# Mixture-of-experts combine: weights applied in the copy out of PSUM, rows added to x1 in DRAM by an accumulating indirect store

## What was changed

- ScalarE's copy of an item's result out of PSUM scales each row by its routing weight. A third set of small products on TensorE (`is_w`) makes the table of weights (`slot_w`).
- The indirect store adds into `xs` (x1) in DRAM instead of writing to `ys`. A store waits for the landing of the one before it, since a token's two rows lie in different items; the first waits for x1's own store.
- At the end x2 is read from `xs` in four loads, squared, and normalised; the reads of `ys` and the two weighted additions are gone, as is the early load of `x_back`. The table of ScalarE's square root is loaded ahead.
- Row lists come straight from token numbers, so that empty slots fall beyond the bound of the indirect transfers; the tiles `spread`, `slot_of`, `half_of`, `filled`, `past` and `value` and their steps go. The weights are worked out ahead of the table `tab`.
- `w_hi` and `w_lo` of one ring slot now lie side by side, so the first half of the third expert's w1 and w3 is loaded two mixer products earlier. In the last mixer stage the logits of a pair of tiles go between the two products of the next one.
- The first item starts on each half of its rows as it is ready, and doesn't look up its buffer. The load of `gfin` moves to SyncE; two products that only kept TensorE busy (`WARM_ROWS`) go.

```diff
-        w_hi = [at(f"w_hi{s}", [P, 2, K, P], F32R, R0 + 16 * KB + 8 * KB * s) for s in range(2)]
-        w_lo = [at(f"w_lo{s}", [P, 2, K, P], F32R, R0 + 32 * KB + 8 * KB * s) for s in range(2)]
+        w_hi = [at(f"w_hi{s}", [P, 2, K, P], F32R, R0 + 16 * KB + 16 * KB * s) for s in range(2)]
+        w_lo = [at(f"w_lo{s}", [P, 2, K, P], F32R, R0 + 24 * KB + 16 * KB * s) for s in range(2)]
...
             sp.wait_ge(S["w_lo_ready"], PEND)
             load2(1, 1)
+            sp.wait_ge(S["mm_done"], 2 * PEND - 2)
+            load13(2, 2, 0)
             sp.wait_ge(S["x1_ready"], K // 2)
             store_x(0)
             sp.wait_ge(S["mm_done"], 2 * PEND)
-            load13(2, 2)
+            load13(2, 2, 1)
             sp.wait_ge(S["x1_ready"], K)
...
             sp.wait_ge(S["x_stored"], 32 * TT)
-            for k in range(K // 2):
-                sp.dma_start(ew13[3][0][:, k, :, :], w13[3, :, k]).then_inc(w13_ld[3][0], 16)
-            sp.wait_ge(S["rows_stored"], 16 * TT)
-            load13(3, 3, 1)
+            for h in range(2):
+                if h:
+                    sp.wait_ge(S["rows_stored"], 16 * TT)
+                for k in range(K // 2):
+                    sp.dma_start(ew13[3][h][:, k, :, :], w13[3, :, h * K // 2 + k]).then_inc(w13_ld[3][h], 16)
...
-            sp.dma_start(x_back[:, :, :], xs.rearrange("(t p) d -> p t d", p=P)).then_inc(S["x_back_ld"], 16)
+            sp.dma_start(gfin_sb[:, :], gfin.partition_broadcast(P)).then_inc(S["gfin_ld"], 16)
 
 
             sp.wait_ge(S["all_stored"], 1)
             for t in range(TT):
-                sp.dma_start(got[0][t][:, :], ys[t * P:(t + 1) * P, :]).then_inc(gathered[t], 16)
+                sp.dma_start(x_back[:, t, :], xs[t * P:(t + 1) * P, :]).then_inc(gathered[t], 16)
             for t in range(TT):
...
                     pe.wait_ge(S["x1T_ready"], 2 * q - 2)
                 tile(mm[s][0], s, 0, m_hi, m_lo, S["m_lo_ready"] if q == 0 else None)
-                tile(mm[s][1], s, 1, m_hi, m_lo)
                 if q:
                     for m in (2 * q - 2, 2 * q - 1):
                         logits(m)
                         to_tokens(m)
+                tile(mm[s][1], s, 1, m_hi, m_lo)
             for m in (K - 2, K - 1):
                 logits(m)
...
                 for a in range(2 * TT):
                     for j in range(2):
                         last = nc.tensor.matmul(mm[1][1][j * SLOTS:(j + 1) * SLOTS, s * RUNS:(s + 1) * RUNS],
-                                                is_q[:, a, at_s], is_item[:, a, :],
+                                                is_q[:, a, at_s], is_x[:, a, :],
                                                 start=(a == 0), stop=(a == 2 * TT - 1))
             last.then_inc(S["rows_ps"], 1)
-
-
-            for _ in range(WARM_ROWS):
-                nc.tensor.matmul(mm[0][1][:, :], ident, cst[:, 0:T], start=True, stop=True)
+            pe.wait_ge(S["found_ready"], 2)
+            for s in range(2):
+                at_s = slice(s * SLOTS, (s + 1) * SLOTS)
+                for a in range(2 * TT):
+                    for j in range(2):
+                        last = nc.tensor.matmul(mm[0][1][j * SLOTS:(j + 1) * SLOTS, s * RUNS:(s + 1) * RUNS],
+                                                is_q[:, a, at_s], is_w[:, a, :],
+                                                start=(a == 0), stop=(a == 2 * TT - 1))
+            last.then_inc(S["rows_ps"], 1)
+
+
...
                 for k in range(K):
                     last = nc.tensor.transpose(tr[k // 4][:, k % 4, :], xg[:, k * P:(k + 1) * P], ident)
+                    if k == 3:
+                        last.then_inc(S["xgT_half"], 1)
...
-            def up(s, w, before, turn):
+            def up(s, w, before, turn, first=False):
 
 
                 for k in range(K):
+                    if first and k % 4 == 0:
+                        pe.wait_ge(S["first_rows"], k // 4 + 1)
                     for j in range(2):
                         last = nc.tensor.matmul(mm[s][0][j * SLOTS:(j + 1) * SLOTS, :], xgT[:, k, s * SLOTS:(s + 1) * SLOTS],
                                                 ew13[w][k // 4][:, k % 4, j, :], start=(k == 0), stop=(k == K - 1))
...
             rows_T()
-            pe.wait_ge(S["xgT_ready"], 1)
-            up_item(0, 0, None)
+            pe.wait_ge(w13_ld[0][0], FIRST)
+            up(0, 0, None, FIRST, True)
...
-            def copy_y(n, s, stored):
+            def copy_y(n, s, stored, i):
 
                 if stored is not None:
                     act.wait_ge(y_st[s], stored)
                 act.wait_ge(S["y_ps"], n + 2)
-                A(ey[s][:, :], mm[s][1][:, :], ACT.Copy).then_inc(S["y_copied"], 1)
+                A(ey[s][:, :], mm[s][1][:, :], ACT.Copy, scale=slot_w[:, s, ds(i, 1)]).then_inc(S["y_copied"], 1)
 
             up_sigmoid(0, 0)
+            act.wait_ge(S["rows_ready"], 3)
             for n in range(2):
                 copy_T(n, n)
                 up_sigmoid(n + 1, 1 - n)
-                copy_y(n, n, None)
+                copy_y(n, n, None, 0)
             last_pair = act.value_load(tab[0:1, T_N + 1:T_N + 2], min_val=PAIRS_MIN - 1, max_val=ITEMS // 2 - 1)
             with act.Fori(1, last_pair) as i:
                 for s in range(2):
                     copy_T(2 * i + s, s)
...
+
+            A(small[:, 3:4], eps_ln, ACT.Sqrt)
             for t in range(TT):
-                act.dma_start(got[1][t][:, :], ys[T + t * P:T + (t + 1) * P, :]).then_inc(gathered[t], 16)
-            for t in range(TT):
-                act.wait_ge(S["both_added"], t + 1)
+                act.wait_ge(gathered[t], 16)
                 A(junk[:, :], x_back[:, t, :], ACT.Square, accum_out=sum_sq[:, t:t + 1]).then_inc(S["ss_ready"], 1)
                 act.wait_ge(S["ss_ready"], t + 1)
...
-            def store(i, s):
+            def store(i, s, before):
+
 
                 n = 2 * i + s
+                pool.wait_ge(*before)
                 pool.wait_ge(S["y_rows"], n + 1)
                 pool.wait_ge(S["y_copied"], n + 1)
                 pool.sem_inc(S["y_store"], 1)
                 nc.gpsimd.indirect_dma_start(
-                    ys_halves, bass.IndirectOffsetOnAxis(ap=item_rows[s][:, :], axis=0), ey[s][:, :], None,
-                    bounds_check=4 * T - 1, oob_is_err=False).then_inc(y_st[s], 16)
+                    xs_halves, bass.IndirectOffsetOnAxis(ap=item_rows[s][:, :], axis=0), ey[s][:, :], None,
+                    bounds_check=2 * T - 1, oob_is_err=False, compute_op=ALU.add).then_inc(y_st[s], 16)
...
             fetch_pair(0 + 2)
-            store(0, 0)
-            store(0, 1)
+            store(0, 0, (S["x_stored"], 32 * TT))
+            store(0, 1, (y_st[0], 16))
             with pool.Fori(1, pairs) as i:
                 store_rows(i, 0, 16 * i)
                 store_rows(i, 1, 16 * i)
                 fetch_pair(i + 2)
-                store(i, 0)
-                store(i, 1)
+                store(i, 0, (y_st[1], 16 * i))
+                store(i, 1, (y_st[0], 16 * i + 16))
             stored = pool.snap(pairs * 16)
...
             for q in range(4):
                 for j in range(2):
+                    if q and j:
+                        for m in (2 * q - 2, 2 * q - 1):
+                            dve.wait_ge(S["x1_ps"], m + 1)
+                            V.tensor_copy(x_tok[:, :, m * P:(m + 1) * P], tr[m % 2][:, :, :]).then_inc(S["x1_ready"], 1)
                     m = 2 * q + j
                     dve.wait_ge(S["mm_done"], 2 * PW + m + 1)
                     TTo(x1T[:, m, :], mm[q % 2][j][:, :], x1T[:, m, :], ALU.add).then_inc(S["x1T_ready"], 1)
-                if q:
-                    for m in (2 * q - 2, 2 * q - 1):
-                        dve.wait_ge(S["x1_ps"], m + 1)
-                        V.tensor_copy(x_tok[:, :, m * P:(m + 1) * P], tr[m % 2][:, :, :]).then_inc(S["x1_ready"], 1)
...
-            step(TTo(value8, cst[:, C_TOK:C_TOK + 8], pos8, ALU.subtract))
             step(TTo(is_item[:, :, :], over(cst[:, C_ITEM:C_ITEM + RUNS], [P, 8, RUNS], 1), over(item8, [P, 8, RUNS], 2),
                      ALU.is_equal))
-            step(TTo(is_item[:, :, :], is_item[:, :, :], over(value8, [P, 8, RUNS], 2), ALU.mult))
+            from_token = [P, TT, RUNS]
+            for k in range(2):
+                at_k = slice(k * TT, (k + 1) * TT)
+                last = TTo(is_x[:, at_k, :], is_item[:, at_k, :],
+                           over(cst[:, C_TOK + TT:C_TOK + 2 * TT], from_token, 2), ALU.mult)
+            step(last)
             step(TTo(is_q[:, :, :], over(to_128[:, :], [P, 8, P], 1), over(q8, [P, 8, P], 2),
                      ALU.is_equal))
             dve.sem_inc(S["found_ready"], 1)
 
             owner = scr[:, :].rearrange("p (i e) -> p i e", e=E)
             step(TTo(owner, over(iend, [P, ITEMS, E], 1), over(cst[:, C_ITEM:C_ITEM + ITEMS], [P, ITEMS, E], 2), ALU.is_le))
-            dve.wait_ge(S["slots_ready"], 4)
```

(117 more changed lines are left out.)

## What the kernel has to compute

```python
x1 = x + mixer_block(x, ...)                 # large products, gates, convolutions
hf = rms_norm(x1, norm_ffn)
g_idx = argmax(hf @ w_group + b_group)       # one of 4 groups, weight g_p
top_logit, top_idx = top_k(expert logits inside the group, 2)
top_w = softmax(top_logit) * g_p
# each expert e on the rows sent to it (1,024 token-expert pairs in all)
y_row = (silu(xe @ w1[e]) * (xe @ w3[e])) @ w2[e]
x2 = x1 + segment_sum(y_row * top_w, token)
out = rms_norm(x2, norm_final)
```

## Where the time went without the edit

| | |
|---|---|
| device time, median of 3 runs (lowest to highest) | 1185.64 us (1185.52 to 1188.31) |
| the profiled execution: its time, its span | 1187.78 us, 1186.0 us |
| busy: TensorE, VectorE, ScalarE, GpSimd | 92%, 38%, 24%, 35% |
| moved, mean over the span | 287.99 MB, 243 GB/s |
| indirect stores `ys<-ey`: count, median to landing | 36, 8.4 us |
| loads of expert weights `ew<-in_w` of 2,048 KB: count, median to landing | 94, 29.4 us |

### One profiled run, no edit

One profiled execution on the slowest core, in us unless ns is written; L12 is line 12 of the kernel. 1 busy time (PEld: TensorE's weight loads), 2 busy tenths in 40 slices (PEclk: granted clock), 3 DMA queues, 4 the chain that ended last, 5 costly groups with the idle time before them and its releaser, 6 DMA issues.

```text
span 1186.0 us, 14613 instructions
## 1 busy us (share of the span) xinstructions
PE 1094.6 (92%) x4914; PEld 682.9 (58%) x4915; DVE 450.1 (38%) x703; ACT 287.6 (24%) x366; POOL 409.6 (35%) x382
## 2 busy tenths in 40 slices
PE   7999999999999999999999579997999997798890
PEld 5888888888788888888886323332333332232230
DVE  5999999544365235522212611100010110011005
ACT  6323332213454234423221301110111110010012
POOL 5454576456684355464451001110111111111110
PEclk8999999999999999999999679998999998899995
DMA  6223212221332233323347959999999999999966
GB/s 229 92 86 107 106 72 106 106 103 74 107 112 101 71 142 107 106 80 106 106 197 334 385 223 425 426 425 428 426 429 424 427 427 428 427 428 426 413 262 234
DMA packets 34879, 287.99 MB, mean 243 GB/s; under 512 B 6736, under 2 KB 6880, under 8 KB 15776
## 3 DMA queue, kind: packets, MB, share of 16 engines
q1 hardware_dynamic: 27824, 273.13, 56.9%
q0 software_dynamic: 6448, 12.36, 2.8%
q10 hardware_dynamic: 576, 2.10, 0.5%
HBM read 283.36 MB, written 15.73 MB: 252 GB/s over the span
## 4 chain that ended last, share of the span: by engine, by line
PE 74%; DMA 16%; issue 3%; POOL 3%; DVE 2%; ACT 1%; SPq 0%; POOLq 0%; DVEq 0%; ACTq 0%
PE mm L396 15%; PE mm L395 15%; PE mm L397 15%; PE mm L610 15%; DMA ew<-in_w 14%; PE mm L622 9%; POOL w_lo L922 2%; PE tr L595 1%; POOL sqv_sum L964 1%; DMA xg<-hs,row_x 1%; PE st L602 1%; PE st L521 1%; DVE x_back L1480 1%; DMA xt<-in_xT 1%; DMA got<-ys 1%
## 5 line engine op out<-in xcount | busy, mean ns | idle before, releaser
L922 POOL TENSOR_TENSOR w_lo<-w_raw,w_hi 128x512 fp32r<-128x512 f32 x216 | 281.9, 1336 | 240.6 <-ACT w_hi L686 240.6
L610 PE MATMUL mm<-ew,xgT 128*64 128x512 f32 x1152 | 263.6, 600 | 4.8 <-issue 4.6
L395 PE MATMUL mm<-h_hi,w_hi 128*128 128x512 f32 x576 | 225.5, 392 | 0.0
L396 PE MATMUL mm<-h_lo,w_hi 128*128 128x512 f32 x576 | 224.4, 390 | 0.0
L397 PE MATMUL mm<-h_hi,w_lo 128*128 128x512 f32 x576 | 224.4, 390 | 0.0
L622 PE MATMUL mm<-ew,eactT 128*64 128x512 f32 x576 | 143.8, 646 | 30.4 <-DMA ew<-in_w 29.5
L610 PEld LDWEIGHTS mm<-ew,xgT 128*64 128x64 f32 x1152 | 79.8, 138 | 159.0 <-issue 158.9
L1468 DVE TENSOR_TENSOR eup<-mm,esig 128x256 f32<-128x256 f32 x36 | 15.3, 425 | 402.7 <-ACT esig L871 402.7
L1156 DVE SCALAR_TENSOR_TENSOR tr<-zb_pad,par,tr 128x512 f32<-128x512 f32 x232 | 154.8, 755 | 0.0
L686 ACT ACTIVATE w_hi<-w_raw 128x2048 fp32r<-128x2048 f32 x54 | 103.2, 1911 | 112.3 <-PE mm L397 109.3
L395 PEld LDWEIGHTS mm<-h_hi,w_hi 128*128 128x128 f32 x576 | 108.2, 188 | 23.5 <-issue 0.7
(11 more groups left out here) (265 smaller groups left out, 1181.6 us busy)
## 6 DMA issues: line engine op xcount, KB each, us to landing
ew<-in_w SPq DMA_DIRECT2D x94, 2048.0 KB, 29.4
w_raw<-in_stream SPq DMA_DIRECT2D x54, 1024.0 KB, 4.8
ew<-in_w SPq DMA_DIRECT2D x8, 512.0 KB, 11.4
w_raw<-in_stream SPq DMA_DIRECT2D x4, 512.0 KB, 8.6
xt<-in_xT SPq DMA_DIRECT2D x4, 512.0 KB, 8.2
x1T<-in_xT POOLq DMA_DIRECT2D x1, 2048.0 KB, 10.4
xs<-x_tok SPq DMA_DIRECT2D x8, 256.0 KB, 6.0
hs<-h SPq DMA_DIRECT2D x4, 512.0 KB, 9.0
```

Of the source, the lines that this page charges most:

```text
L395: nc.tensor.matmul(acc[:, :], w_hi[s][:, j, k, :], hi[:, k, :], start=(k == 0), stop=False)
L396: nc.tensor.matmul(acc[:, :], w_hi[s][:, j, k, :], lo[:, k, :], start=False, stop=False)
L610: last = nc.tensor.matmul(mm[s][0][j * SLOTS:(j + 1) * SLOTS, :], xgT[:, k, s * SLOTS:(s + 1) * SLOTS], ew13[w][k // 4][:, k % 4, j, :], s ...
L922: last = TTo(w_lo[s][:, :, at_k, :], w_raw[s][:, :, at_k, :], w_hi[s][:, :, at_k, :].bitcast(F32), ALU.subtract)
```

## A guess before measuring

The expert stage was taken as bound by its weight stream, with DMA engines full at 425 GB/s. 1185.6 - 4 (restart) + 8 (stores) - 11 (tail) = about 1178.5 us, range 1168 to 1188.

## Measured

Run time went up by 2.0%.

| | median of 4 runs | lowest to highest |
|---|---|---|
| before | 1186.09 us | 1185.52 to 1188.31 |
| after | 1210.83 us | 1210.72 to 1211.02 |

The changed kernel is slower by 24.7 us: ratio 1.0205, 95% interval 1.0188 to 1.0221, so clear of noise, though the interval leaves open whether it is more than 2%. The forecast was 1178.5 us, faster, with a range up to 1188.

The account below looks back on a forecast made before the run.

Parts of the forecast that it names:

- waiting for the store before: Expert stage: each store's wait for the one before should be hidden behind the items; no cost was given.
- strongest other side: Adds hold engines for three times plain bytes, serial stores delay fetches; 20 us or more lost gives 1191 us; slower 0.12.
- The price of an add: Expert-stage stores: reading 4.2 MB again costs 9.8 us on full engines; with some overlap, 8 us lost.
- The restart of the stream: Around 690 to 700 us: earlier prefetch, fetch meeting less traffic, and first item starting on half its rows gain 4 us.
- The tail: From last loads to the end: half the bytes read, ScalarE's square paces; 12 us earlier, less 1, so 11 us.
- the 1 us that was set against it: At the kernel's end: a slower last store gives back 1 us of the tail's 12 us gain.

## Looking back

### Why the prediction was wrong

**What the change costs, in one sum.** Three variants of the changed kernel, each of which leaves out part of the sum, take the adds and the waits apart. With plain stores that don't wait for the one before, those of odd items into a tensor of their own, the kernel took 1168.5 us, 18.8 us less than the kernel before in the same series; so the rest of the change is a gain. Adding instead of writing brought it to 1184.4 us (+15.9), and letting each add wait for the one before to 1210.8 us (+26.4, or 27.7 by each kernel's distance from the runs of before in its own series). Waiting alone, with plain stores, cost nothing that can be measured (1168.7 against 1168.5 us), so the two steps are not independent: a wait costs only where the store is an add. The main cause of the slowdown is therefore the serial chain of adding stores: two adds that land one after the other, and the fetch between, take 29.3 us at the median, longer than the 25.6 us that a pair of items takes at the pace of its weights.

**The step that failed: the forecast said that waiting for the store before would be hidden behind the items.** It put this wait at nothing and gave no reason or number, and it didn't add up a pair's round on GpSimd, from one fetch of rows to the next. The round is two landings and 3.7 us of row copies, fetch and issues (one round of 29.5 us in the changed kernel, less landings of 15.44 and 10.32 us). With plain stores that wait, a round took 24.3 us at the median, with landings of 12.2 us for the first and 8.0 us for the second store of a pair. That is below the 25.6 us that a pair took on average at the pace of the weights (17 rounds in 434.5 us, and in 434.4 us with plain stores and no wait), so the wait was hidden, with 1.3 us of room a pair.

Adds that wait landed in 14.5 and 11.0 us, and the round took 29.3 us at the median, above that pace: 13 of 17 rounds took 28.8 us or more, and all 17 took 474.5 us. The 40.0 us more than with plain stores that wait are nearly all that the adds and the waits cost together (42.3 us). Once the stores are late, the next fetch of rows, which GpSimd issues behind them, is late as well: TensorE stood 52.4 us waiting for rows between 700 and 1150 us, and for none in the kernel before. The DMA engines brought 394 GB/s instead of 427 from 760 to 1100 us.

The forecast did name serial stores that delay the fetches as its strongest other side, at 1191 us for 20 us or more lost to them and to the engines together. It gave a slower kernel a chance of 0.12, and the price was too low: adds and waits cost 42.3 us. That other side also had an add hold the engines for three times the plain bytes, where the engine time was about twice, by the estimate below.

**The price of an add: a term that was mis-sized.** The forecast took 8 us, as if the 4.2 MB were read once more at the stream's rate, some of it overlapped. Without waits the adds cost 15.9 us. In the trace the DMA engines were full either way, at 417 GB/s with adds and 427 without between 760 and 1100 us, and the software queue's share of the engines rose from 5.4% to 8.2%, an estimate of 13 us over 36 stores. Most of the 15.9 us is thus, by this estimate, engine time taken from the weights; TensorE waited only for weights there. It isn't told by bytes: the bytes of the queue did not rise (6.80 MB with adds, 7.00 without), but its packets did, from 4,112 to 5,616. The adds moved in 1,604 packets of 2,048 bytes, 177 ns each, which took 5.2% of the engines; the plain stores moved in packets of 4,096 bytes, 160 ns each. Those packets, which the fetches use too, took 2.5% in the kernel that adds and 5.0% in the plain one, so that plain stores took an estimate of 2.5%, and an add held the engines about twice as long.

**The restart of the stream: the right way, and larger than said.** The forecast gave 4 us, an estimate without a sum; the first store is issued 6.7 us earlier (717.3 to 710.6). The fetch of the first rows is issued 0.4 us earlier and takes 7.15 us instead of 9.34, with the DMA engines 0.60 busy between 680 and 690 us instead of 0.76; both were forecast. The first product starts 2.1 us after the rows land instead of 5.2. There the change starts on half the rows, as forecast, and doesn't look up the item's buffer, which the forecast left out; no run takes these two apart. The chain has the first 48 matmuls of the expert stage in the kernel before, then in the changed one:

```profile
694.34 12.83 PE mm L610 x48
```

```profile
688.65 11.64 PE mm L615 x48
```

These matmuls are 1.2 us shorter, which the forecast didn't have. The granted clock was 0.95 of full speed between 690 and 700 us (0.55 before), so that the first item is at the 2.4 GHz level for most of that time where it was mostly at 1.2 GHz; in the 10 us ahead of it TensorE was busy for 8.4 us instead of 6.1.

**The tail: right.** The forecast gave 11 us; from the last store to the end it is 10.2 us less (28.8 to 18.6). The last add takes 3.76 us to land where the last plain store took 2.60, which is the 1 us that was set against it.

**Why the wait is there.** A token's two rows lie in items of different experts, and two adds to one row must not overlap. The Trainium skill's page "DMA: Bandwidth & Descriptors", section "Rules for kernel authors", says that an accumulating DMA reads its destination and writes it later with nothing holding the bytes in between, and that one should wait for the earlier DMA's semaphore. No run here shows an addition lost; adds into one tensor without waits were not tried.

**Why the first store of a pair is the longer.** It follows the fetch on the same queue, 1.4 us behind it in the changed kernel. In the kernel that adds without waits it took 14.7 us to land where the second took 11.5 (11.2 and 8.1 with plain stores and no waits). The distance to the fetch varies in that last kernel, and the landing with it: first stores issued 1.5 and 1.6 us behind a fetch took 12.1 and 11.9 us, those issued 7.2 and 8.5 us behind one took 8.3 and 8.2 us, no more than a second store. That fits the page "DMA: Bandwidth & Descriptors" of the Trainium skill, section "Two DMAs through the same engine are not ordered", by which the descriptors of one queue of one DMA engine start in order. The fetch was not moved by itself in any run, so that it is the reason is well supported, not shown.

**What stays open.** Why an add moves its rows in packets of half the size, with 177 ns for 2,048 bytes where a plain store takes 160 ns for 4,096, and why it needs some 3 us more to land: the trace shows all of these, not what the engines do in that time. Nor was a kernel run that adds into two tensors and counts both: the 1184.4 us leave the odd items out of the sum, so what reading them as well would cost is not known.

### What to carry to other kernels

A dependence that turns independent transfers into a chain has to be priced as a round: add up the landings under the load of the stage in question, with the work between them, and compare that with the period of whatever paces the stage. A margin of 1.3 us a pair (a round of 24.3 us against 25.6) was used up by landings that were 2.3 and 3.0 us longer: a wait that is free with one kind of transfer can pace the kernel with another. Before moving a sum into the DMA, time the adding transfer itself beside a full stream: here it cost 15.9 us even without the waits, most of the 18.8 us that the rest of the change gave, by its shorter tail and earlier restart above all.

### What the runs showed of the hardware

- An adding indirect store of 128 half rows of 2 KB takes 1.58 us of GpSimd to issue, against 1.00 us for a plain one, and has 64 more packets on average (8,608 against 6,304 on the software queue in 36 stores, with 11.85 and 11.84 MB). Its rows move in packets of 2,048 bytes, 177 ns each, where a plain store's move in packets of 4,096 bytes, 160 ns each.
- Under a full weight stream, and without waits for the store before, it lands in 14.7 us (first store of a pair, behind a fetch) or 11.5 us (second), against 11.2 or 8.1 us for a plain one; at the end of the kernel, with the engines nearly free, in 3.76 us.
- The profile's count of bytes read from HBM doesn't rise with adds: it is 279.17 MB for the changed kernel and for the same kernel with plain stores alike.
